# Two norms with the bias moved into the hi/lo split, an interleaved pair of w_q tiles and five more weight buffers in a one-layer streaming step

### Which function is being tuned?

```python
def _layernorm(x, g, b):
    xc = x - jnp.mean(x, axis=-1, keepdims=True)
    var = jnp.mean(xc * xc, axis=-1, keepdims=True)
    return xc * lax.rsqrt(var + LN_EPS) * g + b

h = _layernorm(concat(meta, x), ln_in_g, ln_in_b)
p = h @ w_in                                    # RWKV part and attention (FoX) part
mix = concat(rwkv7(p_r), fox(p_f)) @ w_out
h = _layernorm(ALPHA * h + mix, ln1_g, ln1_b)
# peer(h): 8 heads, product keys, 128 x 128 experts of one neuron
q = (h @ peer_w_q).reshape(T, 8, 2, 128)
s1, s2 = q[:, :, 0] @ keys1.T, q[:, :, 1] @ keys2.T
best, idx = top16(top16(s1) + top16(s2)); gate = softmax(best)
peer = sum_k gate * gelu(h . peer_u[idx]) * peer_v[idx]
h = _layernorm(ALPHA * h + peer, ln2_g, ln2_b)
```

### What does the change do?

- In both norms that are followed by a split, VectorE does two operations per channel tile: `(x * g) * (1/sd)`, and, once ScalarE has made the high half, `(x + b) - hi`. ScalarE makes the high half with the bias added. Before there were three: times 1/sd, times g plus b, minus hi. For the input norm ScalarE adds the bias to `hT` itself afterwards, in eight operations that are new.
- The second weight tile is split inside the input norm, and the split of the fourth comes one item sooner in the program.
- The first two w_q tiles are taken together, channel tile by channel tile, each as the norm delivers it.
- Three more raw buffers and two more for the high half, in the space of `xm`, serve w_q. All w_q low halves are GpSimd's; before, the first was VectorE's.
- A square root of one column is taken before the first norm. There are fewer hold matmuls (28 to 16, 22 to 13, and none between the channel tiles of the first w_q tile).
- The second norm's mean takes its last channel tile straight from `X1`. The first two expert groups no longer wait for the last scores' copy.

```diff
 RAWS, HIS = 3, 2
-POOL_ITEMS = [*range(I_WQ + 1, N_ITEMS)]
...
+def raw_slot(i):
+
+    q = i - I_WQ
+    if q < 0:
+        return i % RAWS
+    return RAWS + q % 6 if q % 6 < 3 else (I_WQ + q % 6 - 3) % RAWS
+
+
+def hi_slot(i):
+
+    q = i - I_WQ
+    if q < 0:
+        return i % HIS
+    return HIS + q % 4 if q % 4 < 2 else (I_WQ + q % 4 - 2) % HIS
+
+
+def ahead(i, slot):
+
+    return max((x for x in range(i) if slot(x) == slot(i)), default=None)
+
+
+def raw_loads(i):
+
+    return sum(raw_slot(x) == raw_slot(i) for x in range(i + 1))
 
...
+        more = Region(xm_at, xm_at + RW_TILES * TC * 4)
+        wlo += [at(f"wlo{i}", [P, D], xm_at + 4096 * (i - RAWS), F32R) for i in range(RAWS, RAWS + 3)]
+        raw += [more.put(f"wraw{i}", [P, D]) for i in range(RAWS, RAWS + 3)]
+        whi += [more.put(f"whi{i}", [P, D], F32R) for i in range(HIS, HIS + 2)]
...
             def load(i):
-                if i >= RAWS:
-                    sp.wait_ge(s_item, i - RAWS + 1)
-                sp.dma_start(raw[i % RAWS][:], wbig[i]).then_inc(s_raw[i % RAWS], 16)
+                if ahead(i, raw_slot) is not None:
+                    sp.wait_ge(s_item, ahead(i, raw_slot) + 1)
+                if i == I_WQ:
+                    sp.wait_ge(s_mxl, NJ + NG)
+                sp.dma_start(raw[raw_slot(i)][:], wbig[i]).then_inc(s_raw[raw_slot(i)], 16)
...
                 if i == RAWS - 1:
-                    sp.wait_ge(s_ln, KT)
+                    sp.wait_ge(s_nr, KT)
                     sp.dma_start(lfs[:, 0, 0:PAST], clf).then_inc(s_clf, 16)
...
-            for i in range(I_WQ + 1, N_ITEMS):
+            for i in range(I_WQ, N_ITEMS):
                 wlo_of(i)
...
             def whi_of(i):
-                act.wait_ge(s_raw[i % RAWS], 16 * (i // RAWS + 1))
-                if i >= HIS:
-                    act.wait_ge(s_item, i - HIS + 1)
-                A(whi[i % HIS][:], raw[i % RAWS][:], ACT.Copy).then_inc(s_whi, 1)
+                act.wait_ge(s_raw[raw_slot(i)], 16 * raw_loads(i))
+                if ahead(i, hi_slot) is not None:
+                    act.wait_ge(s_item, ahead(i, hi_slot) + 1)
+                if i in (I_WQ, I_WQ + 1):
+                    act.wait_ge(s_mxl, NJ + NG)
+                A(whi[hi_slot(i)][:], raw[raw_slot(i)][:], ACT.Copy).then_inc(s_whi, 1)
...
+            act.wait_ge(s_onesg, 1)
+            own(A(SD[:, 0:1], ones[:, 0:1], ACT.Sqrt))
             norm_squares(0, xin, SQ0)
             whi_of(0)
             norm_root(0, SD[:])
             act.wait_ge(s_small, 80)
             A(wfh[:], wfs[:], ACT.Copy).then_inc(s_wfh, 1)
             for j in range(KT):
-                act.wait_ge(s_ln, j + 1)
-                A(hTh[:, j, :], hT[:, j, :], ACT.Copy).then_inc(s_hhi, 1)
-                if j == 0:
+                act.wait_ge(s_nr, j + 1)
+                A(hTh[:, j, :], hT[:, j, :], ACT.Identity, bias=col("ln_in_b", j)).then_inc(s_hhi, 1)
+                if j == 2:
                     whi_of(1)
 
             act.wait_ge(s_const, 1)
             whi_of(2)
+            whi_of(3)
+            for j in range(KT):
+                act.wait_ge(s_hlo, j + 1)
+                A(hT[:, j, :], hT[:, j, :], ACT.Identity, bias=col("ln_in_b", j)).then_inc(s_ht, 1)
 
             act.wait_ge(s_fz, 1)
...
             for i in range(I_WO):
-                if 2 <= i < I_WO - 1:
+                if 3 <= i < I_WO - 1:
                     whi_of(i + 1)
...
-            for i in range(I_WO + 2, I_WQ):
+            for i in range(I_WO + 2, I_WQ + 1):
                 whi_of(i)
             norm_squares(1, X1, SQ1)
-            whi_of(I_WQ)
+            whi_of(I_WQ + 1)
             norm_root(1, SD[:, 0:TQ])
             for j in range(KT):
-                act.wait_ge(s_ln, KT + j + 1)
-                A(H1h[:, j, :], X1[:, j, :], ACT.Copy).then_inc(s_h1h, 1)
+                act.wait_ge(s_nr, KT + j + 1)
+                A(H1h[:, j, :], X1[:, j, :], ACT.Identity, bias=col("ln1_b", j)).then_inc(s_h1h, 1)
...
-            for i in range(I_WQ + 1, N_ITEMS):
-                whi_of(i)
-                q = i - 1 - I_WQ
+            whi_of(I_WQ + 2)
+            whi_of(I_WQ + 3)
+            for q in range(2 * PH):
                 query(q)
+                if q + 4 < 2 * PH:
+                    whi_of(I_WQ + q + 4)
                 if q >= 3 and q % 2:
                     score((q - 3) // 2)
-            query(2 * PH - 1)
-            score(PH - 2)
             for c in range(4):
                 quarter(c, c, 16)
             score(PH - 1)
...
             variance(0, SQ0, ones)
-            hold(7, 28)
+            hold(7, 16)
...
-            def item(i, xh, xl, ready=None, between=None, ks=range(KT)):
+            def item(i, xh, xl, between=None, ks=range(KT)):
                 if ks[0] == 0:
                     split(i)
-                w, v = whi[i % HIS], wlo[i % RAWS]
+                w, v = whi[hi_slot(i)], wlo[raw_slot(i)]
                 for k in ks:
-                    if ready is not None:
-                        hold(5, 3 if k else 0)
-                        pe.wait_ge(ready, k + 1)
                     if between is not None:
                         between(k)
...
-            pe.wait_ge(s_sum, KT - 1)
-            mm(PS[:, MEAN_BANK, 0:TQ], ones[:], SD[:, 0:TQ], start=True, stop=True).then_inc(s_mean, 1)
+            pe.wait_ge(s_sum, KT - 2)
+            mm(PS[:, MEAN_BANK, 0:TQ], ones[:], SD[:, 0:TQ], start=True, stop=False)
+            pe.wait_ge(s_wo, KT)
+            mm(PS[:, MEAN_BANK, 0:TQ], ones[:], X1[:, KT - 1, :], start=False, stop=True).then_inc(s_mean, 1)
             variance(1, SQ1, ones)
-            hold(5, 22)
+            hold(5, 13)
 
 
...
-            for i in range(I_WQ, N_ITEMS):
+            for k in range(KT):
+                pe.wait_ge(s_h1l, k + 1)
+                for i in (I_WQ, I_WQ + 1):
+                    item(i, H1h, H1l, ks=range(k, k + 1))
+            for i in range(I_WQ + 2, N_ITEMS):
                 q = i - I_WQ
-                if q >= 2:
-                    pe.wait_ge(s_qev, q - 1)
-                item(i, H1h, H1l, ready=s_h1l if i == I_WQ else None)
+                pe.wait_ge(s_qev, q - 1)
+                item(i, H1h, H1l)
                 if q >= 2 and q % 2 == 0:
                     scores_of_head(q // 2 - 1)
...
+            for e in range(RIT):
+                if e == 2:
+                    pe.wait_ge(s_scev, PH - 1)
+                up(e, e)
             pe.wait_ge(s_scev, PH)
-            for e in range(RIT):
-                up(e, e)
             with pe.Fori(1, PAIRED) as k:
                 for e in range(RIT):
...
+                dve.wait_ge(s_whi, i + 1)
+                tt(wlo[raw_slot(i)][:], raw[raw_slot(i)][:], whi[hi_slot(i)][:].bitcast(F32), ALU.subtract).then_inc(s_wlo, 1)
+
             def norm_center(n, X):
                 dve.wait_ge(s_mean, n + 1)
                 for k in NORM_ORDER[n]:
                     tt(X[:, k, :], X[:, k, :], PS[:, MEAN_BANK, 0:X.shape[2]], ALU.subtract).then_inc(s_xc, 1)
 
-            def norm_apply(n, X, out, sd, g_, b_, lo=None):
-
-
+            def norm_root(n, X, sd):
                 dve.wait_ge(s_sd, n + 1)
                 own(v.reciprocal(sd, sd))
                 dve.wait_ge(s_xc, KT * n + KT)
-                for j in range(KT + 3 if lo else KT + 1):
+
+            def norm_apply(n, X, out, sd, g_, b_, lo, between=None):
+
+                dst, hi, hi_done, done = lo
+                norm_root(n, X, sd)
+                for j in range(KT + 1):
                     if j < KT:
-                        tt(X[:, j, :], X[:, j, :], sd, ALU.mult).then_inc(s_nr, 1)
-                    if out is not None and 1 <= j <= KT:
-                        dve.wait_ge(s_nr, KT * n + j)
-                        v.tensor_scalar(out[:, j - 1, :], X[:, j - 1, :], col(g_, j - 1), col(b_, j - 1), ALU.mult,
-                                        ALU.add).then_inc(s_ln, 1)
-                    if lo and j >= 3:
-                        dst, hi, hi_done, done = lo
-                        dve.wait_ge(s_ln, KT * n + j - 2)
-                        dve.wait_ge(hi_done, j - 2)
-                        tt(dst[:, j - 3, :], out[:, j - 3, :], hi[:, j - 3, :].bitcast(F32), ALU.subtract).then_inc(done, 1)
-
-            def wlo_of(i):
-                dve.wait_ge(s_whi, i + 1)
-                tt(wlo[i % RAWS][:], raw[i % RAWS][:], whi[i % HIS][:].bitcast(F32), ALU.subtract).then_inc(s_wlo, 1)
+                        v.scalar_tensor_tensor(out[:, j, :], X[:, j, :], col(g_, j), sd, ALU.mult, ALU.mult).then_inc(s_nr, 1)
+                    if j:
+                        dve.wait_ge(hi_done, j)
+                        v.scalar_tensor_tensor(dst[:, j - 1, :], out[:, j - 1, :], col(b_, j - 1), hi[:, j - 1, :].bitcast(F32),
+                                               ALU.add, ALU.subtract).then_inc(done, 1)
+                    if between is not None:
+                        between(j)
 
```

(32 more changed lines are left out.)

### What did one profiled run look like?

How to read it: one execution, slowest core, us unless ns; L and a number is a source line. 1 busy time by engine, 2 the same in 40 slices (tenths; PEclk the granted TensorE clock), 3 DMA queues, 4 the chain that set the end, 5 groups by cost and what they waited for, 6 DMA issues and landing times.

```text
span 1450.1 us, 34910 instructions
## 1 busy us (share of the span) xinstructions
PE 1393.7 (96%) x11459; PEld 1332.0 (92%) x11459; DVE 996.7 (69%) x2321; ACT 680.6 (47%) x1447; POOL 494.5 (34%) x663
## 2 busy tenths in 40 slices
PE   7999999889999999999999999999999999999996
PEld 5877787778898999999999999999999999999995
DVE  5337767665499997688888888865555555555555
ACT  3456533222444666644444444444444444444444
POOL 4000021110257999866666666662000000000000
PEclk9999999999999999999999999999999999999999
DMA  3352110003133544444444444444555555455552
GB/s 121 112 157 76 60 60 4 3 10 108 68 119 104 147 139 138 146 124 120 119 123 116 122 117 122 120 142 137 148 148 152 147 150 149 147 151 148 149 148 84
DMA packets 85225, 168.70 MB, mean 116 GB/s; under 512 B 9850, under 2 KB 11402, under 8 KB 84970
## 3 DMA queue, kind: packets, MB, share of 16 engines
q1 hardware_dynamic: 85162, 167.84, 39.5%
HBM read 164.80 MB, written 2.97 MB: 116 GB/s over the span
## 4 chain that ended last, share of the span: by engine, by line
PE 80%; DVE 7%; POOL 6%; issue 4%; ACT 3%; DMA 0%; POOLq 0%; ACTq 0%; SPq 0%; DVEq 0%
PE PS L983 22%; PE PS L985 22%; PE PS L984 22%; POOL hlo L593 5%; PE PS L1378 5%; PE PS L1080 1%; DVE TT L1451 1%; PE PS L971 1%; POOL wlo L565 1%; PE PS L978 1%; DVE FSQ L1650 1%; DVE GSD L1613 1%; ACT whi L636 1%; DVE wlo L1451 1%; PE PS L1345 0%
## 5 line engine op out<-in xcount | busy, mean ns | idle before, releaser
L593 POOL TENSOR_TENSOR hlo<-hraw,hhiq 128x256 fp32r<-128x256 f32 x512 | 397.3, 785 | 134.9 <-ACT hhiq L636 132.3
L983 PE MATMUL PS<-H1h,hhiq 128*128 128x320 f32 x1024 | 343.3, 335 | 3.7 <-POOL hlo L593 2.4
L636 ACT ACTIVATE hhiq<-hraw 128x256 fp32r<-128x256 f32 x508 | 211.3, 418 | 256.7 <-PE PS L985 232.2
L985 PE MATMUL PS<-H1h,hlo 128*128 128x320 f32 x1024 | 315.4, 308 | 0.0
L984 PE MATMUL PS<-H1l,hhiq 128*128 128x320 f32 x1024 | 315.1, 308 | 0.0
L985 PE MATMUL PS<-Wh,hlo 128*128 128x320 f32 x1016 | 313.9, 309 | 0.0
L983 PEld LDWEIGHTS PS<-H1h,hhiq 128*128 128x128 f32 x1024 | 193.6, 189 | 8.3 <-POOL hlo L593 5.3
L984 PEld LDWEIGHTS PS<-H1l,hhiq 128*128 128x128 f32 x1024 | 193.4, 189 | 0.0
L985 PEld LDWEIGHTS PS<-H1h,hlo 128*128 128x128 f32 x1024 | 192.2, 188 | 0.0
L985 PEld LDWEIGHTS PS<-Wh,hlo 128*128 128x128 f32 x1016 | 190.7, 188 | 0.0
L1861 DVE TENSOR_SCALAR oh<-iotak,pair 128x128 f32<-128x128 f32 x320 | 129.1, 403 | 47.7 <-PE PS L1378 42.9
(11 more groups left out here) (322 smaller groups left out, 2575.5 us busy)
## 6 DMA issues: line engine op xcount, KB each, us to landing
hraw<-in_uT SPq DMA_DIRECT2D x256, 256.0 KB, 2.6
hraw<-in_vE SPq DMA_DIRECT2D x254, 256.0 KB, 2.6
wraw<-in_wbig SPq DMA_DIRECT2D x50, 512.0 KB, 3.3
xin<-in_xT SPq DMA_DIRECT2D x4, 336.0 KB, 4.3
out_yT<-XF SPq DMA_DIRECT2D x4, 320.0 KB
ckx<-in_ckT SPq DMA_DIRECT2D x2, 512.0 KB, 6.5
vs<-in_cv SPq DMA_DIRECT2D x1, 768.0 KB, 6.3
out_ko<-kx SPq DMA_DIRECT2D x1, 672.0 KB
```

The source lines that it names most:

```text
L593: nc.gpsimd.tensor_tensor(hlo[q // 2 % 4][:, cols_], hraw[q // 2 % 4][:, cols_], hhiq[q % 4][:].bitcast(F32), ALU.subtract).then_inc(s_hlo ...
L636: return nc.scalar.activation(out, in_, f, **kw)
L983: mm(out, whi_, xhi, start=start, stop=False)
L985: return mm(out, wlo_, xhi, start=False, stop=stop)
```

### What were the times without the change?

| | |
|---|---|
| time, median of 3 runs | 1455.38 us (1455.29 to 1455.8) |
| the profiled execution, own time | 1452.19 us |
| its span | 1450.1 us |
| TensorE busy (PE) | 1393.7 us, 96% |
| VectorE busy (DVE) | 996.7 us, 69% |
| ScalarE busy (ACT) | 680.6 us, 47% |
| GpSimd busy (POOL) | 494.5 us, 34% |
| chain of waits, by engine | PE 80%, DVE 7%, POOL 6%, issue 4%, ACT 3% |
| granted clock, mean | 0.996 of full speed |

### Faster or slower?

Run time went down by 1.3%.

The changed kernel takes 1436.35 us (median of 4, 1435.95 to 1437.6) against 1455.59 us (1455.29 to 1455.98): ratio 0.9869, 95% interval 0.9852 to 0.9886, or 19.2 us faster. The kernel before was timed again beside the experiments, with medians of 1453.53 (7 executions), 1455.04 (13) and 1455.4 us (10), so its own time is known to about 2 us and the gain is 17 to 19 us. The changed kernel's profiled execution took 1437.6 us, that of the kernel before only 1452.19, so this pair of traces shows 14.2 us. A second trace of the kernel before (1456.19 us, last experiment) shows the rest. The table is worked out from starts and ends in the traces (us). A copy here is ScalarE's, of a sum that TensorE has finished; "half clock" is 1.2 of 2.4 GHz.

The account below looks back on a forecast made before the run. TensorE was taken to bound most of the span, waiting at two places for a norm and split weights. Gains of 8.2, 5.4, 1.9 and about 0.5 us made 16 us in all: 1439.5 us, range 1433 to 1447.

Parts of the forecast that it names:

- Input norm: At the input norm, TensorE's waits and low clock around the second and fourth weight tiles would go, 8.2 us in sum.
- low clock at the second tile: Behind the input norm, 4.00 us at a clock of 0.57 would go with the split moved into the norm, 1.7 us.
- an earlier start: At the input norm, two channel operations for three and a shorter way to the first low half, 1.9 us.
- the fourth tile's split: The split at 45.06 us, in future one buffer ahead, held TensorE for an estimated 1.4 us.
- Second norm: At the second norm, a hidden second w_q tile, an earlier norm end and a shorter third-tile wait, 5.4 us in sum.
- Late w_q splits: Late w_q splits on GpSimd, up to 4.07 us, stalled TensorE some 1.9 us in all; four high slots hide them.
- an earlier expert loop: Starting the expert loop before the last scores' copy would give about 0.5 us.
- ScalarE's added bias passes: Eight added passes, some 3.9 us, before the logits' exponential were expected to cost under 1 us.
- The way to the other side: Fewer hold matmuls drop the clock to 0.57 at both norms, added passes delay splits: 1460 us; chance of slower 0.03.

Follow-up runs that it names:

- last experiment: The kernel before, profiled a second time with no edit: median 1455.4 us of 10 executions, the profiled one 1456.19 us.

### Why was the prediction right?

The forecast was 1439.5 us (1433 to 1447), 16 us faster; 1436.35 us was measured, 19.2 us faster. The main cause is that the first tiles behind the two norms are ready sooner: 8.5 us were won from the input norm to the values, 5.5 us from the last w_out sum to the third w_q tile, of 14.2 us between the two traces (the gains and losses of the other stages nearly cancel). The largest single part that was shown is the split of the second weight tile. It stood behind the input norm, TensorE idled for 3.2 us and then ran for a while at half clock; putting it back there alone cost 5.2 us in its stage and 5.8 us in all.

The other parts, put back alone against the changed kernel's 1436.35 us: three operations per channel tile in both norms 1443.1 us, three raw and two high buffers 1440.9, the second w_q tile behind the first 1438.5, and this with its split late besides 1441.2. These costs and the 5.8 add up to more than the gain, so the parts overlap and none has a share of its own.

1. Input norm, forecast 8.2 us: 3.2 of idle time and 1.7 of low clock at the second tile, 1.9 from an earlier start, 1.4 from the fourth tile's split. From the first centring to the first value copy the kernel went from 39.98 to 31.45 us, 8.5 won. With the second tile's split put back behind the norm alone, the stage took 36.64 us and the kernel 1442.1: 3.5 us of idle time and 1.7 us of half clock. The first value matmul came 10.15 us after the first centring against 11.87, so 1.7 sooner, and a wait of 1.55 us at the fourth tile is gone. With three operations per channel tile put back alone (in both norms) the stage took 34.36 us, an estimated 1.5 of the 2.9 lost by the clock (3.1 us of matmuls at half speed). The term was right in size and in its parts.
2. Second norm, forecast 5.4 us: the second w_q tile's 3.7 us hidden in the norm's pace, the norm done 1.4 us sooner, the wait for the third tile's split 0.3 us shorter. From the last w_out sum to the third w_q tile the kernel went from 25.67 to 20.19 us, 5.5 won. The sum was right by luck, since two parts were off in opposite directions. Counted from the last w_out sum, TensorE was through with what it computes as the norm delivers at 21.64 us before (one tile) and at 18.58 now (two tiles): 3.1 sooner and not 1.4. The last low half came at 17.21 us against 19.11; with three operations put back alone it came at 18.58, so 1.4 of the 1.9 are the two operations' and 0.5 are left for the shorter way to the mean and the rest. The other 1.2 us are TensorE's lag behind the norm, which shrank; before, three hold matmuls stood between the channel tiles, and taking them out was not tested alone. The second tile's 3.8 us no longer stand behind the norm. But TensorE's wait for a split, 0.2 us before the second tile in the kernel before, became 1.6 us before the third: 1.4 longer and not 0.3 shorter. With the two tiles taken in turn and all else kept, the stretch took 21.33 us: taking them together is worth 1.1, since the third tile's split on GpSimd sets the pace in any case. With the second tile's copy and split late besides, it took 25.23 us: having it split in time is worth 3.9, about 1.6 of it by the clock, in a kernel whose norm is already short.
3. Late w_q splits, forecast 1.9 us, and an earlier expert loop, 0.5 us. The stretch from the third w_q tile to the last query copy went from 62.25 to 59.54 us in the first pair of traces, 2.7 won; but in a second trace of the kernel before it was 60.34, only 0.8 more. The split of 4.07 us on GpSimd, on which the term rested, was an event of that one execution (the longest in the second trace was 2.96). The expert loop came 0.5 us sooner after the last query copy, as forecast. With the five buffers taken away alone the kernel took 1440.9 us, and what showed, in the slowest of its executions, was 1.6 us of wait at the third tile, 2.5 us of half clock in it and a wait of 1.8 us at the start of the expert loop.
4. ScalarE's added bias passes, forecast under 1 us. From the last value matmul to the second key item's first one it took 4.6 us in both kernels. From the first value copy to the last w_out sum the changed kernel took 310.81 us against 309.83, with a stretch of 3.4 us at half clock at 159.9 us. Three kernels with the same passes and without such a stretch took 309.5 to 310.0 us there (the one with the second tile's split put back, the one with fewer buffers, the one with the late w_q split), and the one without the passes 309.4. So the passes cost 0.6 us at most.
5. What the forecast left out is the clock outside the two places it looked at. The first trace of the kernel before was of one of its shortest executions (1452.19 us; its timed ones took 1455.3 to 1456.0). A second one, 1456.19 us, shows half clock at 104.1 to 110.9 and at 367.0 to 370.4 us, in stages that are 2.5 and 1.7 us longer. The changed kernel's four executions were 1435.95 to 1437.6. Hence 14 us between the first pair of traces, 18 between the second trace and the changed kernel's, and 19.2 between the medians. Which executions get such a stretch wasn't settled. The last stage, from the first expert group on, was 1.0 us longer in the changed kernel and in the second trace of the kernel before alike, for no reason that was looked for.

The way to the other side (fewer hold matmuls, the clock falls at both norms) did not come in the trace of the change. It did in the kernel with three operations per channel tile and the changed kernel's hold matmuls: TensorE waited 2.7 and 3.0 us for the first low half of the two norms, against 1.2 and 1.6, the clock fell at 24.4 and at 369.2 us, and the kernel took 1443.1 us. So the shorter norm is also what lets the change do with fewer hold matmuls; the old number of them with the longer norm and the early split was not run.

### What carries over to other kernels?

When a norm feeds a matmul whose weights need preparing (here, splitting into halves), count back from the moment the first normalised tile arrives: every weight tile that TensorE will want before the helpers are free again has to be prepared ahead of it, and one short operation placed behind the norm can cost several times its length (here 5.2 us for 1.14). Before crediting an interleaving with a whole hidden tile, ask what the next tile waits for; the gain is only the gap that closes. And take a second trace of the kernel before when its profiled execution is not at its median.

### What did the runs show of the hardware?

The granted clock fell to half (1.2 of 2.4 GHz) in stretches of 3.4 or 6.8 us whose place changed between executions of one kernel: 31.4 and 304.5 us in one trace, 32.5, 104.1, 309 and 367 us in another. In the changed kernel TensorE was busy 2.18 of the 3.40 us before the fall at 159.9 us, and its next 3.40 us ran at half clock. In the first trace of the kernel before it was busy for less, 1.25 of 3.40 us (third line), and the clock stayed; in the second trace it was busy 1.21 of 3.40 us at the same place in the program and the clock fell. So from the busy time alone the fall could not be told here:

```profile
156.50:159.90 3.40, 2.18 (x15) 1.56 (x14) 3.33 (x8) 1.93 (x7) 0.71 (x2) 1.00 0.49 154
159.90:163.30 3.40, 3.40 (x13) 3.40 (x13) 3.25 (x7) 2.32 (x6) 0.00 (x0) 0.50 0.00 0
...
360.30:363.70 3.40, 1.25 (x6) 0.47 (x4) 1.99 (x5) 0.49 (x2) 0.00 (x0) 1.00 0.46 154
```

The start varies too: the same sixteen passes of the first mean took 6.2 us in the first trace of the kernel before, 6.7 in the second and 7.3 after the change, as the clock rose at 7.5, 8.6 and 9.7 us. The Trainium skill, "TensorE: Matmul & The Clock Gate", Part 1, says that how many matmuls run at the low clock from the start on differs between executions of one kernel; the two traces of the kernel before agree (clock up at 7.5 and at 8.6 us).

An operation on two tensors with a scalar read from a column took VectorE 544 ns for 128x320, where operations on two tensors without such a column took 480 to 486. Started back to back, the former followed each other every 0.46 us, the latter every 0.40.
